# Four first weight panels in pieces by contraction chunk, in a two-layer decoder trunk on eight cores

**Profiler page.** How to read it: one execution, slowest core, us unless ns; L and a number is a source line. 1 busy time by engine, 2 the same in 40 slices (tenths; PEclk the granted TensorE clock), 3 DMA queues, 4 the chain that set the end, 5 groups by cost and what they waited for, 6 DMA issues and landing times.

```text
span 578.2 us, 8798 instructions; the slowest of 8 cores (575.9 to 578.2 us)
## 1 busy us (share of the span) xinstructions
PE 565.1 (98%) x3432; PEld 526.8 (91%) x3432; DVE 404.5 (70%) x578; ACT 294.2 (51%) x415; POOL 48.4 (8%) x59
## 2 busy tenths in 40 slices
PE   6999999999999999999999999999999999999995
PEld 5899999999999999999999999979998887888884
DVE  3988656667686666666444444588778858999993
ACT  4623323224455555554333333375667658888871
POOL 4300000015200000000011111170000000000001
PEclk7899999999999999999999999999999999999998
DMA  7953333444444444444444444499966547999981
GB/s 212 341 200 134 118 109 114 135 125 154 155 142 153 150 150 147 145 146 154 152 153 156 153 150 145 147 260 332 336 187 186 179 141 219 317 346 332 322 288 36
DMA packets 31289, 108.74 MB, mean 188 GB/s; under 512 B 3600, under 2 KB 5136, under 8 KB 31248
## 3 DMA queue, kind: packets, MB, share of 16 engines
q1 hardware_dynamic: 31248, 108.19, 58.5%
HBM read 107.65 MB, written 0.52 MB: 187 GB/s over the span
## 4 chain that ended last, share of the span: by engine, by line
PE 95%; DVE 2%; DMA 1%; ACT 0%; SPq 0%; issue 0%; DVEq 0%; ACTq 0%
PE bank L472 21%; PE bank L473 21%; PE bank L476 21%; PE bank L481 7%; PE bank L483 7%; PE bank L482 7%; PE bank L652 2%; DMA w_raw<-weights 1%; DVE w_lo L1010 1%; PE bank L654 1%; PE score_banks L614 1%; PE bank L706 1%; PE turn_banks L626 1%; PE score_banks L472 1%; PE score_banks L476 1%; PE bank L674 1%
## 5 line engine op out<-in xcount | busy, mean ns | idle before, releaser
L1010 DVE TENSOR_TENSOR w_lo<-w_raw,w_hi 128x1024 fp32r<-128x1024 f32 x173 | 211.2, 1241 | 30.8 <-ACT w_hi L796 28.3
L796 ACT CAST w_hi<-w_raw 128x1024 fp32r<-128x1024 f32 x173 | 175.8, 1045 | 25.6 <-PE bank L476 19.4
L472 PE MATMUL bank<-xn_hi,w_hi 128*128 128x320 f32 (+1 forms) x432 | 140.4, 325 | 0.0
L473 PE MATMUL bank<-xn_hi,w_lo 128*128 128x320 f32 (+1 forms) x432 | 139.9, 324 | 0.0
L476 PE MATMUL bank<-xn_lo,w_hi 128*128 128x320 f32 (+1 forms) x432 | 139.8, 324 | 0.0
L473 PE MATMUL bank<-z_hi,w_lo 128*128 128x320 f32 x320 | 98.9, 309 | 0.0
L472 PE MATMUL bank<-z_hi,w_hi 128*128 128x320 f32 x320 | 98.9, 309 | 0.0
L476 PE MATMUL bank<-z_lo,w_hi 128*128 128x320 f32 x320 | 98.9, 309 | 0.0
L472 PEld LDWEIGHTS bank<-xn_hi,w_hi 128*128 128x128 f32 x432 | 81.1, 188 | 1.9 <-issue 0.2
L473 PEld LDWEIGHTS bank<-xn_hi,w_lo 128*128 128x128 f32 x432 | 81.1, 188 | 1.9 <-issue 0.2
L476 PEld LDWEIGHTS bank<-xn_lo,w_hi 128*128 128x128 f32 x432 | 81.2, 188 | 1.7
(11 more groups left out here) (203 smaller groups left out, 837.7 us busy)
## 6 DMA issues: line engine op xcount, KB each, us to landing
w_raw<-weights SPq DMA_DIRECT2D x173, 512.0 KB, 4.0
h_raw<-weights SPq DMA_DIRECT2D x15, 512.0 KB, 9.3
xq_raw<-weights SPq DMA_DIRECT2D x10, 512.0 KB, 9.8
h<-x_t SPq DMA_DIRECT2D x8, 224.0 KB, 8.1
w_raw<-weights SPq DMA_DIRECT2D x4, 256.0 KB, 8.6
gfin<-gain_final SPq DMA_DIRECT2D x1, 512.0 KB, 14.7
out_q<-final SPq DMA_DIRECT2D x2, 192.0 KB, 2.2
far_dist<-dist SPq DMA_DIRECT2D x1, 320.0 KB, 6.8
```

The source lines that it names most:

```text
L472: pe.matmul(out, w_hi[:, hi_slot(p), w], hi[:, k, cols], start=begins, stop=False)
L473: pe.matmul(out, panel_lo(p)[:, w], hi[:, k, cols], start=False, stop=False)
L796: act.copy(w_hi[:, hi_slot(p), :], panel_raw(p)).then_inc(hi_done, 1)
L1010: dve.tensor_tensor(panel_lo(p), panel_raw(p), w_hi[:, hi_slot(p), :].bitcast(F32), ALU.subtract).then_inc(lo_done, 1)
```

**Timings so far.**

- time, median of 3 (lowest to highest): 580.46 us (579.81 to 580.76)
- the profiled execution: 580.02 us, span of its slowest core 578.2 us
- TensorE busy: 565.1 us, 98% of the span
- VectorE, ScalarE, GpSimd busy: 404.5, 294.2, 48.4 us
- chain that ended last: TensorE 95%, VectorE 2%, DMA 1%
- DMA: 108.74 MB, mean 188 GB/s

**Computes.**

```python
def rmsnorm(x, g):
    return x * lax.rsqrt(jnp.mean(x * x, axis=-1, keepdims=True) + EPS) * g

def short_conv_mixer(h, w_in, conv_w, w_out):
    b, c, u = jnp.split(h @ w_in, 3, axis=-1)
    up = jnp.pad(c * u, ((0, 0), (CONV_WIDTH - 1, 0), (0, 0)))
    conv = sum(conv_w[k] * up[:, CONV_WIDTH - 1 - k: CONV_WIDTH - 1 - k + S] for k in range(CONV_WIDTH))
    return (b * conv) @ w_out

h = x + short_conv_mixer(rmsnorm(x, norm_mix[0]), w_a_in[0], conv_w[0], w_a_out[0])
h = h + jnp.square(jax.nn.relu(rmsnorm(h, norm_mlp[0]) @ w_up[0])) @ w_down[0]
...   # then shared keys and values, dilated attention, w_o, a second MLP, a final rmsnorm
```

**Modification.** The first four panels are laid out anew in memory, so that each 256 KB piece holds one contraction chunk of all four panels. SyncE loads the constants, then x chunk and piece by turns, eight times. TensorE works chunk by chunk on the four panels at once, each in its own bank. Units up to the output projection use six banks (two of them those that the scores use later) instead of four. VectorE evicts the first unit raw and multiplies it by the second, before the reciprocal root is there; the squared root is multiplied in afterwards, and the gate of unit 2 is evicted ahead of that. ScalarE squares all eight chunks of x, VectorE adds them up, and GpSimd does none of it. The high parts of panels up to 9 (6 before) are made ahead of the loop over the units.

```diff
-EARLY = 2
+EARLY, FIRST_BANKS = 4, 6
-X_POOL = KC - 3
-AHEAD = HI_RING + 1
+AHEAD = EARLY + HI_RING
...
         def bank(u):
-            return score_banks[:, u * HALF:(u + 1) * HALF] if u < EARLY else banks[u % BANKS]
+            n = u % FIRST_BANKS
+            if u < U_OUT and n < 2:
+                return score_banks[:, n * HALF:(n + 1) * HALF]
+            return banks[(n if u < U_OUT else u) % BANKS]
+
+        def held(u):
+            if u < U_OUT:
+                return u - FIRST_BANKS
+            if u < U_OUT + BANKS:
+                return max(t for t in range(U_OUT) if t % FIRST_BANKS >= 2 and t % FIRST_BANKS % BANKS == u % BANKS)
+            return u - BANKS
...
-            load_half(0, 0, half_ready)
             sp.dma_start(cst[:, :], consts).then_inc(cst_ready, 16)
-            load_x(range(2))
-            load_half(1, 0, half_ready)
-            load_x(range(2, KC // 2))
-            for p in range(EARLY):
-                load_half(p, 1, raw_ready)
-            load_x(range(KC // 2, KC))
+            for k in range(KC):
+                load_x([k])
+                load_half(k // 2, k % 2, raw_ready if k % 2 else half_ready)
...
+            for k in range(KC):
+                pe.wait_ge(hi_done if k % 2 else half_hi, k // 2 + 1)
+                pe.wait_ge(xhi_done, k + 1)
                 for n in range(EARLY):
-                    if c == 0:
-                        pe.wait_ge(half_lo, n + 1)
...
+                    p, w, width = early(k, n)
+                    pe.matmul(bank(U_IN + n)[:, 0:width], w_hi[:, p, w], xn_hi[:, k, 0:width], start=k == 0, stop=False)
+                pe.wait_ge(xn_ready, k + 1)
+                for n in range(EARLY):
+                    p, w, width = early(k, n)
+                    pe.matmul(bank(U_IN + n)[:, 0:width], w_hi[:, p, w], xn_lo[:, k, 0:width], start=False, stop=False)
+                pe.wait_ge(lo_done if k % 2 else half_lo, k // 2 + 1)
+                for n in range(EARLY):
+                    p, w, width = early(k, n)
+                    mm = pe.matmul(bank(U_IN + n)[:, 0:width], panel_lo(p)[:, w], xn_hi[:, k, 0:width], start=False,
+                                   stop=k == KC - 1)
...
+            for k in range(KC):
+                x_hi([k])
+                if k % 2:
+                    first_hi(k // 2, 1, raw_ready, hi_done)
+                else:
+                    first_hi(k // 2, 0, half_ready, half_hi)
+                act.activation(x_sq[:, k, :], h[:, k, :], ACT.Square).then_inc(x_squared, 1)
+            for p in range(EARLY, AHEAD):
                 hi_part(p)
-
-            act.wait_ge(sq_ready, 1)
             root(0, rstd, COLS)
...
+            for k in range(KC):
+                x_lo([k])
+                if k % 2:
+                    first_lo(k // 2, 1, hi_done, lo_done)
+                else:
+                    first_lo(k // 2, 0, half_hi, half_lo)
+            lo_part(EARLY)
+            for k in range(1, KC):
+                dve.wait_ge(x_squared, k + 1)
+                ins = dve.tensor_tensor(sq_sum[:, :], sq_sum[:, :] if k > 1 else x_sq[:, 0, :], x_sq[:, k, :], ALU.add)
...
+            lo_part(EARLY + 1)
             for n in range(3 * KC):
...
+                if n == 0:
+                    dve.tensor_copy(tmp2[:, :], sums[:, 0:COLS]).then_inc(dve_freed, 1)
...
+                    times, ready = sums, dve_freed
+                    if j == 0:
+                        dve.tensor_tensor(tmp2[:, :], tmp2[:, :], sums[:, 0:COLS], ALU.mult).then_inc(dve_freed, 1)
+                        for p in range(EARLY + 2, AHEAD):
+                            lo_part(p)
+                        dve.wait_ge(*freed(u))
+                        inverse_rms(0)
+                        dve.wait_ge(panel_done, IN0 + n + 2)
+                        evict_gate(u + 1)
+                        times, ready = rstd2, dve_step
...
-            squares(COLS, X_POOL, lambda k: (x_ready[k], 16)).then_inc(x_squares, 1)
...
+    first = weights[:EARLY].reshape(EARLY, P, KC, P).transpose(1, 2, 0, 3)
+    weights[:EARLY] = first.reshape(P, EARLY, PANEL).transpose(1, 0, 2)
```

More of the change, by code:

```diff
@@ L249, in yoco_core @@
         scratch = z_lo_area + KC * MAIN * 4
+        x_sq, after_sq = place("x_sq", [KC, COLS], F32, z_area + KC * MAIN * 4)
+        assert after_sq <= z_lo_area
         cu, at = place("cu", [LAGS + HALO * FAR], F32, scratch)
@@ L324, in yoco_core @@
         sq_step, sq_ready = sem("sq_step"), sem("sq_ready")
-        x_squares, x_squares_act = sem("x_squares"), sem("x_squares_act")
+        x_squared = sem("x_squared")
         ss_done, std_done, inv_ready, inv_spread = (sem(n) for n in ("ss_done", "std_done", "inv_ready", "inv_spread"))
@@ L517, in _, with early @@
                 pe.matmul(stat[:, 0:P], ones[:, :], ones[:, :], start=True, stop=True)
-            for c in range(0, KC, 2):
-                for n in range(EARLY):
-                    if c == 0:
-                        pe.wait_ge(half_lo, n + 1)
[L523 to L528, removed]
+            def early(k, n):
+                col = k % 2 * HALF + n * P
+                return k // 2, slice(col, col + P), MAIN if n % 3 == 2 else COLS
+            for k in range(KC):
+                pe.wait_ge(hi_done if k % 2 else half_hi, k // 2 + 1)
+                pe.wait_ge(xhi_done, k + 1)
+                for n in range(EARLY):
+                    p, w, width = early(k, n)
[9 more added lines that the diff above has]
+                                   stop=k == KC - 1)
+                    if k == KC - 1:
                         mm.then_inc(panel_done, 1)
@@ L532, in _ @@
                 pe.wait_ge(lo_done, p + 1)
-                if u - BANKS >= EARLY:
-                    pe.wait_ge(*freed(u - BANKS))
+                if held(u) >= 0:
+                    pe.wait_ge(*freed(held(u)))
                 weights_still(p, bank(u)[:, 0:width], xn_hi, xn_lo, range(KC), slice(0, width)).then_inc(panel_done, 1)
@@ L817, in x_hi @@
                     gained(xn_hi[:, k, :], h[:, k, :], MIX0, k).then_inc(xhi_done, 1)
-            first_hi(0, 0, half_ready, half_hi)
             act.wait_ge(cst_ready, 16)
[L822 to L833, removed]
+            for k in range(KC):
[6 more added lines that the diff above has]
+            for p in range(EARLY, AHEAD):
                 hi_part(p)
-            act.wait_ge(sq_ready, 1)
             root(0, rstd, COLS)
@@ L1039, in inverse_rms, with evict_gate @@
                 dve.sem_inc(rstd_taken, 1)
+            def evict_gate(u):
+                dve.tensor_tensor(gate[:, :], bank(u)[:, 0:MAIN], rstd[:, 0:MAIN], ALU.mult).then_inc(dve_freed, 1)
             def first_lo(p, half, hi_ready, done):
@@ L1050, in x_lo @@
                     gained_lo(xn_lo[:, k, :], h[:, k, :], MIX0, k, xn_hi[:, k, :]).then_inc(xn_ready, 1)
-            first_lo(0, 0, half_hi, half_lo)
             dve.wait_ge(cst_ready, 16)
[L1055 to L1070, removed]
+            for k in range(KC):
[8 more added lines that the diff above has]
+                ins = dve.tensor_tensor(sq_sum[:, :], sq_sum[:, :] if k > 1 else x_sq[:, 0, :], x_sq[:, k, :], ALU.add)
+                if k < KC - 1:
+                    step(ins)
+            ins.then_inc(sq_ready, 1)
+            lo_part(EARLY + 1)
             for n in range(3 * KC):
@@ L1075, in _ @@
                 dve.wait_ge(panel_done, IN0 + n + 1)
-                if part == 0:
+                if n == 0:
+                    dve.tensor_copy(tmp2[:, :], sums[:, 0:COLS]).then_inc(dve_freed, 1)
+                    dve.wait_ge(*freed(u))
+                elif part == 0:
                     dve.tensor_tensor(tmp2[:, :], sums[:, 0:COLS], rstd2[:, :], ALU.mult).then_inc(dve_freed, 1)
@@ L1080, in _ @@
                 elif part == 1:
+                    times, ready = sums, dve_freed
[3 more added lines that the diff above has]
+                            lo_part(p)
+                        dve.wait_ge(*freed(u))
+                        inverse_rms(0)
+                        dve.wait_ge(panel_done, IN0 + n + 2)
+                        evict_gate(u + 1)
+                        times, ready = rstd2, dve_step
+                        steps.add()
                     body = COLS - HALO
-                    dve.tensor_tensor(cu[:, HALO:LAGS], tmp2[:, 0:MAIN], sums[:, 0:MAIN],
+                    dve.tensor_tensor(cu[:, HALO:LAGS], tmp2[:, 0:MAIN], times[:, 0:MAIN],
                                       ALU.mult).then_inc(dve_step, steps.add())
                     dve.tensor_tensor(by_lag(cu[:, LAGS:])[:, :, 1:], by_lag(tmp2[:, MAIN:body]),
-                                      by_lag(sums[:, MAIN:body]), ALU.mult).then_inc(dve_step, steps.add())
-                    dve.tensor_tensor(cu[:, 0:HALO], tmp2[:, body:], sums[:, body:COLS],
-                                      ALU.mult).then_inc(dve_freed, 1)
```

(6 more changed lines are left out.)

**Predicted.** TensorE, busy 98% of the span, was taken as the bound, so only the head counts: restart at 11.1 us, 6.2 us at low clock, 5.6 chunks at 2.3 us, end 30.1 against 32.8 us; 577.7 us, between 575.2 and 580.3.

**Effect.** The edit saved 0.72% of the run time.

The time went from 580.16 us (579.81 to 580.76) to 575.85 us (575.54 to 576.69), four runs each: ratio 0.9928, 95% interval 0.9915 to 0.9942, that is 4.3 us less. In the profiled executions the slowest core's span fell from 578.2 to 574.0 us.

The account below looks back on a forecast made before the run.

Parts of the forecast that it names:

- ends 2.7 us sooner: Start of the kernel: the first four panels are done at 30.1 us instead of 32.8 us.
- the head alone sets the time: Whole kernel: TensorE is busy 98% of the span; work after the first four panels is the same and follows behind.
- ScalarE and VectorE keep up: Head: ScalarE needs about 1.9 us a chunk and VectorE 1.4, against TensorE's 2.3 us.
- Again at the low clock for 6.2 us: Head, after TensorE's restart at 11.1 us: low clock for 6.2 us, covering 1.4 chunks; the remaining 5.6 take 2.3 us each.
- 4.4 us a chunk: Head, behind the restart: time for one chunk's twelve matmuls at the low clock, against 2.3 us otherwise.
- The moment of the restart: Head: TensorE restarts at 11.1 us, since the second pair makes up the megabyte that landed at 10.55 us before.
- Nothing is given back: Behind the head: VectorE reaches panel 10's low part about 25.5 us after it, TensorE needs it 27.4 us after.
- The rival named: Panel 10: the margin is short by five microseconds, TensorE stops, time 582.5 us; chance of slower 0.10.

**Why the prediction was right, and where its steps were off.**

The forecast was 577.7 us, faster, by a head (the time until the first four panels are done) that ends 2.7 us sooner; measured were 575.85 us and a head that ends 5.1 us sooner on the slowest core, of which 0.8 us is given back. Direction and mechanism held; the size came out of errors that partly cancel: the head's end was put 2.4 us too late (30.1 against 27.66 us), and a stop behind it at nothing.

**The main cause.** The time fell because TensorE works on all four panels at each chunk of x, so that little work is left when the last input arrives. Before, it had only two panels to work on: core 0 had the last low part of x at 20.5 us, and the rest of the first two panels, 3.5 us of the third and 4.9 us of the fourth still lay behind it; the four were done at 31.7 us, 11.2 us later. In the changed kernel the last low part is there at 21.5 us and the four are done at 26.0 us on that core, 4.5 us later, and nearly all of the time up to then is work at the full clock. With the changed kernel made to take panels 0 and 1 first and 2 and 3 afterwards, nothing else altered, the time was 578.92 us: about 3 of the 4.3 us were lost. On the two cores of that run whose clock stayed at 1.00 the head ended 4.2 us later than in the changed kernel, so the clock is not what was lost. That the head alone sets the time, as the prediction said, holds to a tenth: 5.7 us of head on the median core, less 0.7 us of a new stop, is the 5.0 us of span. That ScalarE and VectorE keep up held too: from 13.98 us on TensorE stopped for neither until the four panels were done.

**"Again at the low clock for 6.2 us": this step failed.** The prediction let TensorE run 6.2 us at the lower clock behind its restart, because the kernel before had done so behind a stop of 2.78 us; it carried that clock over to a kernel with other stops. (Its 4.4 us a chunk also takes all twelve matmuls at 0.37 us, though three of them have 320 columns; scaled by 0.147 to 0.204 us, their pace at the full clock, that is an estimated 0.2 us at the head's end.) With twelve matmuls a chunk the stops were 0.84 and 1.45 us on the slowest core, and the granted clock was 1.00 after them on all eight cores of the profiled execution; the term was 3.1 us and measured 0. But it does not follow that the clock is the gain. When the stops of the kernel before were filled with filler matmuls, the clock stayed at 1.00 on four of the eight cores and the time was 580.12 against 580.22 us: on core 0 TensorE then waited 2.4 us instead of 0.9 us for VectorE's low parts. In these runs the clock cost time by itself where no such wait lay behind it: in the changed kernel with one stop of 5.7 us put in, the work behind the stop took 22.70 us, and 21.16 us when the stop was filled.

**The moment of the restart was off both ways.** The prediction restarted TensorE at 11.1 us, behind the piece that had landed at 10.55 us before. The second piece's high part was made at 9.33 us, not 10.55, so TensorE went on at 10.0 us; but the third piece let it wait 1.45 us more at 13.98 us, a stop that the sum did not have. Together with the clock: 30.1 - 3.1 - 1.1 + 1.45 leaves 27.35, and 27.66 us was measured.

**"Nothing is given back" failed.** VectorE was to reach panel 10's low part 25.5 us after the head; on the slowest core it was done 28.2 us after, and TensorE stopped 0.83 us for it (0 to 1.5 us by core). The sum started the evictions at the head's end, but VectorE was still adding the eight squares (4.5 us) and making panel 5's low part then, and came to them 3.8 us later. The rival named, a stop of five microseconds at panel 10, was the right place at a sixth of its size.

**What else the change did.** Moving the squares off GpSimd alone gave 1.7 us in the kernel before (578.51 us), since the low parts of x were done 2.9 us sooner. In the changed kernel GpSimd's old work put back as extra work cost nothing in the time of the slowest core (575.86 us) and 1 us of the head on the median core, though VectorE's operations in the head went from 0.69 to 1.05 and 1.12 us on average. So these gains do not simply add: with four panels' work on each chunk, later low parts hold TensorE up less. What the new order of loads, the six banks and the raw eviction give by themselves is not shown.

**What to carry to other kernels.**

At the start of a kernel, count what the engine that sets the time still has to do when its last input arrives, and order the work so that this is little: take each arriving piece through several outputs at once (four here, each in its own bank). A low clock beside a wait is not yet a cost; keep the engine busy there, and see whether it merely waits later. When a head gets shorter, count again from its new end what the engines behind it still have queued: here that cost 0.8 of 5.1 us.

**What was not expected of the hardware.**

The warm-up matmuls at the start took 0.21 us for each half of one (24 halves in 4.95 us) where the same matmuls took 0.118 us at 9 us (24 in 2.84 us, filler matmuls in a stop of the changed kernel), while the profile gives a granted clock of 1.00 for both stretches. In the kernel before with filler matmuls put into its stops, eight halves of the same matmul took 1.05 us on core 0 at a granted clock of 1.00, and 1.91 us on core 1 at 0.50. So the figure for the first five microseconds can't be trusted: by their pace the warm-up matmuls ran at the lower of the two levels. The Trainium skill, TensorE: Matmul & The Clock Gate, in its part on the clock gate, says that the throttled state is the default and that activity releases it; the pace of the warm-up agrees, the clock's column does not.

On core 0 of the kernel before, the clock went to half at 9.2 us although TensorE had stopped there for 0.25 and 0.95 us only; on core 1 of the changed kernel one stop of 1.95 us left it at 1.00. The length of one stop did not tell which way it went.

A 128x512 low part on VectorE took 0.69 us alone and up to 1.65 us beside GpSimd's operations of 0.9 to 1.5 us (1.65 us on core 4 of the changed kernel with GpSimd's work put back). The Trainium skill, SBUF — State Buffer, in its summary of rules for kernel authors, says that where a VectorE instruction has two inputs in SBUF and a GpSimd instruction reads SBUF, the second one to issue waits until the first has finished; the traces agree in size, in that VectorE's operation, which has two such inputs, grew by as much as 0.96 us, about one operation of GpSimd.
